# A fifth weight slot for the experts, made of the transposed normed state and half of the branch results' buffer

**Trace summary.** The page is one execution under the profiler, slowest core; times in us unless marked ns, Lnnn a source line. Parts: engine busy times, 40 slices in busy tenths (PEclk is TensorE's granted clock), DMA queues, the critical chain, the costliest instruction groups (busy, mean ns, idle before and its releaser), DMA issues.

```text
span 2514.1 us, 27547 instructions
## 1 busy us (share of the span) xinstructions
PE 2117.8 (84%) x10741; PEld 1214.8 (48%) x10741; DVE 642.2 (26%) x1490; ACT 361.1 (14%) x879; POOL 388.3 (15%) x325
## 2 busy tenths in 40 slices
PE   5998789999988988888888868779987878888885
PEld 2444454444453444444444446447855544544443
DVE  2265431111144111111111135532123111111111
ACT  1111220000010111111111121121101111111111
POOL 0000000000005122222222200000003222222232
PEclk9999899999979999889999979758997999989998
DMA  9123852221422799999999743102453999999995
GB/s 324 51 100 127 325 193 92 84 84 39 150 84 105 263 378 368 354 367 348 365 362 367 269 167 131 42 1 93 159 197 144 360 397 377 379 386 382 382 389 188
DMA packets 198717, 589.08 MB, mean 234 GB/s; under 512 B 29146, under 2 KB 36144, under 8 KB 197948
## 3 DMA queue, kind: packets, MB, share of 16 engines
q1 hardware_dynamic: 162720, 531.92, 55.0%
q0 software_dynamic: 33120, 45.16, 7.3%
q10 hardware_dynamic: 2748, 10.23, 1.0%
HBM read 580.54 MB, written 46.07 MB: 249 GB/s over the span
## 4 chain that ended last, share of the span: by engine, by line
PE 57%; DMA 30%; DVE 7%; issue 2%; SPq 2%; ACT 1%; POOL 0%; POOLq 0%; DVEq 0%
DMA ring<-in_moe_w 26%; PE bank L929 13%; PE bank L697 8%; PE bank L1046 6%; PE bank L1041 5%; PE bank L960 3%; PE bank L933 3%; PE bank L1069 3%; PE bank L627 2%; PE bank L1064 2%; DMA ring<-in_w_mod 2%; PE bank L1033 1%; SPq L516 1%; PE bank L1007 1%; PE bank L897 1%
## 5 line engine op out<-in xcount | busy, mean ns | idle before, releaser
L1046 PE MATMUL bank<-ring,B 128*64 128x256 f32 x3488 | 471.0, 431 | 161.9 <-DMA ring<-in_moe_w 161.1
L1046 PEld LDWEIGHTS bank<-ring,B 128*64 128x64 f32 x3488 | 273.8, 155 | 335.3 <-DMA ring<-in_moe_w 182.8
L929 PE MATMUL bank<-hT,ring 128*128 128x512 f32 (+1 forms) x1024 | 345.6, 491 | 9.2 <-DVE A L1575 9.2
L2148 POOL DMA_INDIRECT f_rows<-A x128 | 202.8, 1584 | 813.0 <-DMA f_rows<-A 485.6
L929 PEld LDWEIGHTS bank<-hT,ring 128*128 128x128 f32 x1024 | 196.7, 192 | 146.8 <-issue 133.1
L1718 DVE TENSOR_TENSOR B<-bank,B 128x128 f32<-128x128 f32 (+1 forms) x128 | 39.9, 312 | 792.1 <-ACT B L2046 792.1
L697 PE MATMUL bank<-hT,ring 128*128 128x512 f32 (+1 forms) x608 | 221.8, 518 | 2.3 <-DVE hT L1228 1.2
L1069 PE MATMUL bank<-ring,B 128*64 128x256 f32 x1744 | 212.2, 385 | 1.0 <-ACT B L2054 1.0
L697 PEld LDWEIGHTS bank<-hT,ring 128*128 128x128 f32 x608 | 115.3, 191 | 104.1 <-issue 95.9
L1041 PE MATMUL bank<-ring,B 128*128 128x512 f32 x304 | 137.7, 607 | 17.1 <-DMA ring<-in_moe_w 16.0
L1069 PEld LDWEIGHTS bank<-ring,B 128*64 128x64 f32 x1744 | 115.7, 136 | 61.5 <-ACT B L2054 1.3
(11 more groups left out here) (300 smaller groups left out, 1773.3 us busy)
## 6 DMA issues: line engine op xcount, KB each, us to landing
ring<-in_moe_w SPq DMA_DIRECT2D x384, 1024.0 KB
ring<-in_w_mod SPq DMA_DIRECT2D x16, 3072.0 KB
ring<-in_w_gate SPq DMA_DIRECT2D x16, 2048.0 KB
ring<-in_w_in SPq DMA_DIRECT2D x4, 3072.0 KB
ring<-in_w_branch SPq DMA_DIRECT2D x16, 512.0 KB
ring<-in_w_out SPq DMA_DIRECT2D x4, 2048.0 KB
ring<-in_moe_ws SPq DMA_DIRECT2D x6, 1024.0 KB
ring<-in_w_in SPq DMA_DIRECT2D x2, 2752.0 KB
```

The costliest lines, as they stand in the source:

```text
L929: last = mm(bank[c % 2][:, 0:size], wg[:, k, c * P:(c + 1) * P], hT[:, k, 0:size], start=(k == 0), stop=(k == KD - 1))
L1046: last = mm(bank[2][64 * j:64 * j + 64, 0:256].rearrange("p (i f) -> p i f", i=2), xT[:, at:at + 64], w13[:, :, k, j * P:(j + 1) * P], sta ...
L2148: pool.indirect_dma_start(out=rows_of(f_rows[acc], layer, form), out_offset=bass.IndirectOffsetOnAxis(ap=rows, axis=0), in_=ysb[:, slot, 0 ...
```

**Starting point.**

- Time, median of 3 runs: 2518.19 us (2517.84 to 2519.66)
- The profiled execution: time / span: 2515.92 / 2514.1 us
- TensorE matmul busy: 2117.8 us (84%)
- VectorE / ScalarE / GpSimd busy: 642.2 / 361.1 / 388.3 us
- Mean granted clock of TensorE: 0.912
- DMA traffic: 589.08 MB, mean 234 GB/s
- Chain that ended last: PE 57%, DMA 30% (`ring<-in_moe_w` 26%)

**Task.**

```python
def gated_merge(h, ys, w_gate, b_gate, w_branch, w_out):
    acc = None
    for i, y in enumerate(ys):
        term = jax.nn.sigmoid(h @ w_gate[i] + b_gate[i]) * (y @ w_branch[i])
        acc = term if acc is None else acc + term
    return acc @ w_out

def moe_ffn(h, w_router, b_router, w1, w3, w2, ws1, ws3, ws2):
    scores = jax.nn.sigmoid((h @ w_router).astype(jnp.float32))
    _, idx = lax.top_k(scores + b_router.astype(jnp.float32), TOP_K)
    ...
    def step(acc, inp):
        toks, wr, e = inp
        xb = h_pad[toks]
        a = jax.nn.silu(xb @ w1[e]) * (xb @ w3[e])      # w1, w3: [1024, 256]
        yb = (a @ w2[e]) * wr[:, None]                  # w2: [256, 1024]
        return acc.at[toks].add(yb.astype(jnp.float32)), None
    ...
    shared = (jax.nn.silu(h @ ws1) * (h @ ws3)) @ ws2
    return (acc[:n_tok] + shared.astype(jnp.float32)).astype(h.dtype)
```

**Modification.** The ring's bookkeeping gets a fifth slot, `HIDDEN`, which like slot 3 is for experts alone. It lies in `hT` (w1 and w3) and in the first half of `Y` (w2), which nothing reads from the end of the shared expert's hidden products to the next layer. A load into it waits, the first time in a layer, for the second of these (`sh_p`), and later for the expert that held it.

```diff
+HIDDEN = 4
...
-    held, turns, place, turn, prior = [None] * WSLOTS, [0] * WSLOTS, {}, {}, {}
+    held, turns, place, turn, prior = [None] * (WSLOTS + 1), [0] * (WSLOTS + 1), {}, {}, {}
     for n in order:
         expert = n % UNITS >= U_EXP
         if n % UNITS == U_EXP:
             held[LATENT] = ("latent", n // UNITS)
             given[held[LATENT]] = given[n - U_EXP + U_GATE]
-        free = [i for i in range(WSLOTS) if expert or i != LATENT]
+            held[HIDDEN] = ("hidden", n // UNITS)
+            given[held[HIDDEN]] = given[n - U_EXP + U_SHARED] - 0.5
+        free = [i for i in range(WSLOTS + 1) if expert or i not in (LATENT, HIDDEN)]
         slot = min(free, key=lambda i: -1 if held[i] is None else given[held[i]])
...
+        def expert_slot(n):
+
+            if PLACE[n] == HIDDEN:
+                return (hT[:, :, :].rearrange("p k t -> p (k t)"), Y[:, 0:4, :].rearrange("p a b -> p (a b)"))
+            return w_slot(n)[:, 0:4096], w_slot(n)[:, 4096:6144]
...
             def slot_free(n):
                 m = PRIOR[n]
-                if isinstance(m, tuple):
+                if isinstance(m, tuple) and m[0] == "hidden":
+                    sp.wait_ge(*sh_p.at(m[1], 2))
+                elif isinstance(m, tuple):
                     sp.wait_ge(*aav_p.at(m[1], N_ATT[m[1]]))
...
-                    expert_load(w_slot(n), expert_of(moe_w1, layer, e), expert_of(moe_w3, layer, e),
+                    expert_load(expert_slot(n), expert_of(moe_w1, layer, e), expert_of(moe_w3, layer, e),
                                 expert_of(moe_w2, layer, e), weights_in[PLACE[n]])
...
-                    expert_hidden(form_of(layer, e), w_slot(base + e)).then_inc(h_p.sem, 1)
+                    expert_hidden(form_of(layer, e), expert_slot(base + e)[0]).then_inc(h_p.sem, 1)
...
-                    expert_out(form_of(layer, e), w_slot(base + e)).then_inc(y_p.sem, 1)
+                    expert_out(form_of(layer, e), expert_slot(base + e)[1]).then_inc(y_p.sem, 1)
```

More of the change, by code:

```diff
@@ L341, in build @@
         comb = [src[:, 0:4096].rearrange("p (t d) -> p t d", t=NT) for src in (B,)]
-        weights_in = [sem(f"weights_in{s}") for s in range(WSLOTS)]
+        weights_in = [sem(f"weights_in{s}") for s in range(WSLOTS + 1)]
         in_const, in_res, in_par = sem("in_const"), sem("in_res"), sem("in_par")
@@ L515, in expert_load @@
                 for i, w in enumerate((w1, w3)):
-                    sp.dma_start(dst[:, 2048 * i:2048 * i + 2048].rearrange("p (h n) -> p h n", h=2),
+                    sp.dma_start(dst[0][:, 2048 * i:2048 * i + 2048].rearrange("p (h n) -> p h n", h=2),
                                  w.rearrange("(h p c) f -> p h (c f)", h=2, p=P)).then_inc(done, 16)
-                sp.dma_start(dst[:, 4096:6144].rearrange("p (j d) -> p j d", j=2),
+                sp.dma_start(dst[1].rearrange("p (j d) -> p j d", j=2),
                              w2.rearrange("(j p) d -> p j d", p=P)).then_inc(done, 32)
@@ L602, in _ @@
                                 e = sp.value_load(perm_i[0:1, bass.ds(i, 1)], min_val=0, max_val=NE - 1)
-                            expert_load(ring[:, 0, :], expert_of(moe_w1, layer, e), expert_of(moe_w3, layer, e),
+                            expert_load((ring[:, 0, 0:4096], ring[:, 0, 4096:6144]), expert_of(moe_w1, layer, e), expert_of(moe_w3, layer, e),
                                         expert_of(moe_w2, layer, e), ov["weights"])
@@ L1036, in expert_hidden @@
             def expert_hidden(form, w):
-                w13 = w[:, 0:4096].rearrange("p (i k f) -> p i k f", i=2, k=KD)
+                w13 = w.rearrange("p (i k f) -> p i k f", i=2, k=KD)
                 for k in range(KD):
@@ L1058, in expert_out @@
                 cap = CAPS[form]
-                w2 = w[:, 4096:6144].rearrange("p (j d) -> p j d", j=2)
+                w2 = w.rearrange("p (j d) -> p j d", j=2)
                 for half in range(2):
@@ L1127, in further_passes @@
                             pe.wait_ge(ov["weights"], n * ARRIVED + ARRIVED)
-                            expert_hidden(1, ring[:, 0, :]).then_inc(ov["pe"], 1)
+                            expert_hidden(1, ring[:, 0, 0:4096]).then_inc(ov["pe"], 1)
                             pe.wait_ge(ov["dve"], n * 5 + q * 4 + 4)
@@ L1131, in further_passes @@
                             pe.wait_ge(ov["act"], n * 4 + 3)
-                            expert_out(1, ring[:, 0, :]).then_inc(ov["pe"], 1)
+                            expert_out(1, ring[:, 0, 4096:6144]).then_inc(ov["pe"], 1)
                             pe.wait_ge(ov["dve"], n * 5 + q * 4 + 5)
```

**After the run.** Change in run time: -0.65%.

The changed kernel took 2501.39 us (median of 5 runs, 2497.16 to 2504.51), the kernel before 2517.84 us (5 runs, 2515.30 to 2519.66). The ratio is 0.9935, with a 95% interval of 0.9921 to 0.9949: 16.4 us less, between 12.8 and 19.9 us. The profiled execution took 2504.51 us (span 2502.7 us) and was the slowest of the five, against 2515.92 us (span 2514.1 us) before, so the two traces differ by only 11.4 us. TensorE's mean granted clock was 0.913 against 0.912, and 589.08 MB were moved in both, so neither explains the difference between the two.

A forecast was written before the change was run, and what follows sets the result against it. Weights' transfers were taken to bound both expert stages; 2518.2 us less 17.0 us for two loads (8.8 + 8.2), plus 2.5 us for a later start, gave 2503.7 us; predicted 2503.5 us, range 2499.5 to 2509.5.

The forecast's parts named there:

- The sum: Whole kernel: 2518.2 us less 17.0 us for one load less in each layer's stream, plus 2.5 us, giving 2503.7 us.
- One load per layer moves into idle time: Before expert 0 ends, some 16 us (layer 0) and 19 us (layer 1) move no weights; one load, 8.8 or 8.2 us, fits.
- five slots only lengthen the queue: After the load moved into idle time, the DMA engines are full, so the fifth slot only makes the queue longer.
- The later start: Start of both expert stages: the earlier load runs beside the row table's small transfers, delaying first gather and expert; 2.5 us together.
- way to slower: Row table's transfers stand behind weights, some 11 us late per layer, delaying experts 0 and 5: 2523 us; slower 0.02.

**Why the prediction was right, and where its steps were off.**

**The main cause.** In the experts' stages the transfers of the weights set the time, at 357 to 385 GB/s and 8.2 to 8.8 us for an expert. The fifth slot puts one more expert in front of each of the two saturated streams, 17 us in all. The kernel became 16.4 us faster (12.8 to 19.9). Neither half of the change gives that alone: with the slot used for the fourth expert of each layer only, the kernel gained 6.8 us (3.0 to 10.6), with five slots but nothing loaded in the idle time it gained 9.1 us (5.5 to 12.6), and with both, beside them on the same chip, 16.9 us (11.8 to 21.9).

**The sum.** It was 17.0 us for two loads, less 2.5 us for a later start of the experts: 2503.5 us, range 2499.5 to 2509.5, against 2501.4 us measured. In the traces of two executions layer 0 gave 8.2 and 7.0 us of its 8.8. In layer 1 the last product came 7.5 and 7.9 us earlier, of 8.2, but the last add only 3.2 and 4.5 us. So the traced stages gained 11.4 and 11.5 us: a sum of those terms gives some 2506 us, inside the range too, and that the median came to lie within 2 us of the forecast is in part luck.

**"One load per layer moves into idle time."** It does: expert 4 (the fifth, as they are counted from 0) was issued at 814.5 instead of 837.5 us, and at 1917.5 instead of 1953.3 us. But the prediction went on that from then on five slots only lengthen the queue, and that step was wrong. In layer 0 the DMA engines aren't saturated when the experts begin: TensorE takes 11.4 us for each of the first large experts, a load 8.8 us. With four slots after the first use the slots fill up, and the engines run short of loads: where the fifth slot held the fourth expert alone, nothing was issued from 862 to 881 us, and from 870 to 900 us the engines were 77% busy against 98% in the kernel before. Of the gain of 7.0 to 8.2 us in layer 0, 1.2 us were left. With five slots throughout, but the idle time unused, layer 0 still gained 4.2 us at its last add. So the slot has to stand until the engines are saturated. In layer 1 the weights also moved a little faster with five slots in use, 388 and 389 GB/s against 385 between 2000 and 2450 us; but the kernel that had this rate and left the idle time unused gained nothing at the last product of that layer, so no run shows that the rate is worth time.

**The later start.** Put down as 2.5 us for both layers, it was nothing in layer 0 (the first gather came 145.2 us after the layer's first load before and 144.8 us after the change), and in layer 1 expert 0's output came 0.7 and 2.8 us later. The mechanism is the one named: the row table's transfers run beside weights. This is GpSimd in the kernel before, from the last scatter of the row table to the first gather:

```profile
1924.58 0.97 POOL L2159 DMA_INDIRECT row_table<-A  x1 [0.30 <-issue]
1927.01 1.14 POOL L2167 DMA_DIRECT2D A<-row_table  x2 [1.45 <-DMA row_table<-A]
1934.62 1.08 POOL L2142 DMA_INDIRECT B<-h_rows,A  x1 [6.47 <-DVE A L1707]
```

and after the change:

```profile
1916.73 1.41 POOL L2170 DMA_INDIRECT row_table<-A  x1 [0.30 <-issue]
1923.04 1.14 POOL L2178 DMA_DIRECT2D A<-row_table  x2 [4.89 <-DMA row_table<-A]
1929.46 1.08 POOL L2153 DMA_INDIRECT B<-h_rows,A  x1 [5.29 <-DVE A L1718]
```

The scatters were waited for 4.9 instead of 1.5 us, as weights now run beside them, and from the reading back of the table to the gather it took 6.4 instead of 7.6 us. The Trainium skill, "DMA: Bandwidth & Descriptors", section "Queues, rings and completion order", says that a DMA engine goes round the queues that have work for it and drains a whole packet of one before it turns to the next. By that, a small scatter waits behind packets of weights on the same engines; the trace agrees with it, 4.9 against 1.5 us, though it doesn't part that wait from slower memory. The prediction's way to slower, some 11 us in each layer, didn't come about. Nothing shows that it helps to put the load off. With the new slot filled only after the shared expert's output, so that two loads were issued together, the first gather of layer 1 took 6.4 us instead of 3.5, and the kernel gained 12.1 us (7.8 to 16.4), an interval that overlaps with that of the changed kernel.

**What the prediction didn't see: the adds.** The prediction ends at the products and has no term for what follows them. In layer 1 the last product came 7.5 and 7.9 us earlier, the last add only 3.2 and 4.5 us. Each add into `f_rows` waits for the one before it. While weights were transferred, an add took 7.1 to 9.7 us to land, about as long as an expert's weights; from the first to the last of the 64 it took 538.4 us, 8.55 us for each step. When the weights come earlier the adds fall further behind: from 2080 us on the chain that ended last ran through adds alone, where in the kernel before it ran through the weights' loads until 2483 us. The last add was issued 10.4 and 9.6 us after the last product, against 6.2 us before. With two arrays of results, taken in turn, it was issued 1.4 us after, and the layer's stretch was 7 to 9 us shorter, while the second array cost time elsewhere (the kernel before became some 5 us slower with it). So 3.4 to 4.2 us of the gain in layer 1 were lost to the tail of the adds. The range still held the time because this loss is only a few us.

**What stays open.** The two traces account for 11.4 us, 8.2 in layer 0 and 3.2 in layer 1, where the medians differ by 16.4 us. The profiled execution was the slowest of the five of the changed kernel, 3.1 us above their median; why its executions lie 7 us apart no trace shows. TensorE's mean granted clock was 0.913 in the slowest and 0.917 in the fastest, which may be a cause or go along with it.

**What to carry to other kernels.**

When one stream of transfers sets the time, look for what a further buffer is worth at the moment when the stream becomes saturated: here it was up to one transfer for each such stretch, 8 to 9 us for 24 KB of each partition. It gave that only when it was filled before the stretch and still stood when the engines became saturated; with one of the two alone the kernel had 40 to 54% of the gain. Then look at what follows the stream. Here a chain of adds, each about as long as one transfer, lay hidden behind it, and set the end of the kernel as soon as the stream ended sooner.

**What the runs showed of the hardware.**

- An indirect add of one expert's rows (64 slots) landed in 7.1 to 9.7 us while weights were transferred (changed kernel, 2097 to 2467 us), and in 3.7 to 4.4 us once the last weights were in, with the same bytes. The Trainium skill, "DMA: Bandwidth & Descriptors", section "Latency and other measured facts", has HBM's access latency at 0.2 us on average and 2 us at high load; the growth seen here, some 3 to 5 us for an add, is larger, and what part of it is memory and what part waiting behind other packets no run here tells apart.
- The first gather of layer 1 reached TensorE 3.5 us after its issue with the DMA engines 23% busy, and 6.4 us after it while two experts' weights were under way and the engines 93% busy.
- SyncE's own issues were longer where more loads were outstanding. In the changed kernel, at the start of layer 1's saturated stretch, issuing two pieces of an expert took 8.5 us, where it took 0.9 us shortly before:

```profile
1973.45 0.88 SPq L527 DMA_DIRECT2D ring<-in_moe_w  x2
...
2001.22 8.48 SPq L527 DMA_DIRECT2D hT<-in_moe_w  x2
```

No cost of it shows in the stream: the engines' share is 1.03 between 2000 and 2200 us, against 1.02 in the kernel before.
